# Expert weights in units of four row chunks instead of two

### What does this kernel compute?

```python
D_MODEL, SEQ, N_EXPERTS, TOP_K, D_FF = 1024, 2048, 32, 4, 1024
...
    hid = lax.ragged_dot(xs, w_up, group_sizes) + b_up[e_sorted]
    x_glu = jnp.minimum(hid[:, 0::2], SWIGLU_LIMIT)
    x_lin = jnp.clip(hid[:, 1::2], -SWIGLU_LIMIT, SWIGLU_LIMIT)
    act = x_glu * jax.nn.sigmoid(SWIGLU_ALPHA * x_glu) * (x_lin + 1.0)
    out = lax.ragged_dot(act, w_down, group_sizes) + b_down[e_sorted]
    out = out * gate.reshape(-1)[order][:, None].astype(out.dtype)
    y = jnp.zeros_like(ht).at[tok].add(out)
```

### Which lines change?

A unit holds four row chunks instead of two, so a pair has two units instead of four, each load and each split is twice as large, and there are half as many. The raw buffers are four units instead of eight, the same bytes; as many pairs are held ahead as before. What stood beside the second to fourth unit of a pair is put beside the first or second, on every engine. `ahead`, `loaded`, `held`, `load`, `unit`, `free_bank` and `gate` keep their text and follow `KU`, `PARTS` and `HELD`; ScalarE's gates of the block before stay at its pairs 0 and 1.

```diff
@@ -1753,10 +1753,10 @@
 
     PAIR = 2 * P
     UP, PAIRS = 2 * FF // PAIR, (2 * FF + D) // PAIR
-    KU = 2
+    KU = 4
     PARTS = KD // KU
     UNITS = PAIRS * PARTS
-    AHEAD, RAWS = 4, 8
+    AHEAD, RAWS = 4, 4
     HELD = AHEAD * PARTS
     CHUNKS = FF // P
     BIAS_ROWS = E * CHUNKS // P
@@ -2029,9 +2029,7 @@
                     split(*ahead(b, n, 0))
                     squash(b, n, width)
                     split(*ahead(b, n, 1))
-                    split(*ahead(b, n, 2))
                     split_a(b, n, width)
-                    split(*ahead(b, n, 3))
                 following = Block(act, b + 2)
                 with following.tile(0):
                     split_x(following, 0, used.after(b, UP * PARTS))
@@ -2044,13 +2042,11 @@
                 for n in range(UP, PAIRS):
                     split(*ahead(b, n, 0))
                     take_down(b, n, 0, width)
-                    split(*ahead(b, n, 1))
-                    take_down(b, n, 1, width)
-                    split(*ahead(b, n, 2))
                     if n < UP + 2:
                         with following.tile(n - UP + 1):
                             split_x(following, n - UP + 1, used.after(b, UP * PARTS))
-                    split(*ahead(b, n, 3))
+                    split(*ahead(b, n, 1))
+                    take_down(b, n, 1, width)
                     if n == PAIRS - 2:
                         with now.tile(0):
                             gate(now, 0, 0)
@@ -2137,17 +2133,15 @@
                     split(*ahead(b, n, 0))
                     open_lin(b, n, width)
                     weigh_glu(b, n, width)
+                    multiply(b, n, width)
                     split(*ahead(b, n, 1))
-                    multiply(b, n, width)
-                    split(*ahead(b, n, 2))
                     split_a(b, n, width)
-                    split(*ahead(b, n, 3))
                 with following.tile(0):
                     split_x(following, 0)
                 for n in range(UP, PAIRS):
                     for m in range(PARTS):
                         split(*ahead(b, n, m))
-                        if m == 2 and n < UP + 2:
+                        if m == 0 and n < UP + 2:
                             with following.tile(n - UP + 1):
                                 split_x(following, n - UP + 1)
                     if n == UP + 1:
@@ -2220,7 +2214,7 @@
                     for m in range(PARTS):
                         if n == 0 and m == 1:
                             before = Block(pe, b, PRIOR)
-                        if n == 0 and m == 2:
+                        if n == 1 and m == 0:
                             before.load(LIVE)
                         if n == 2 and m == 0:
                             now = Block(pe, b + 1, PRIOR)
@@ -2236,15 +2230,15 @@
                             unit(b, n, m, x_hi, x_lo, width)
                         else:
                             unit(b, n, m, a_hi, a_lo, width)
-                        if n == 0 and m == 3:
+                        if n == 1 and m == 0:
                             turn_y(before, 1, 0, y_taken.after(b, 0))
                             turn_y(before, 1, 1, y_taken.after(b, 0))
-                        if n == 1 and m == 2:
+                        if n == 1 and m == 1:
                             turn_y(before, 1, 2, y_taken.after(b, 0))
-                        if n == PAIRS - 2 and m == 1:
+                        if n == PAIRS - 2 and m == 0:
                             turn_y(now, 0, 0, y_taken.after(b, 4))
                             turn_y(now, 0, 1, y_taken.after(b, 4))
-                        if n == PAIRS - 1 and m == 1:
+                        if n == PAIRS - 1 and m == 0:
                             turn_y(now, 0, 2, y_taken.after(b, 4))
                     if UP - 1 <= n < UP + 2:
                         turn_x(following, n - UP + 1)
```

### What did one profiled run look like?

The page is one execution under the profiler, slowest core; times in us unless marked ns, Lnnn a source line. Parts: engine busy times, 40 slices in busy tenths (PEclk is TensorE's granted clock), DMA queues, the critical chain, the costliest instruction groups (busy, mean ns, idle before and its releaser), DMA issues. The chain is left out here.

```text
span 5156.7 us, 98426 instructions
## 1 busy us (share of the span) xinstructions
PE 4866.7 (94%) x31318; PEld 4470.1 (87%) x31319; DVE 2492.6 (48%) x4946; ACT 2044.4 (40%) x3890; POOL 551.2 (11%) x451
## 2 busy tenths in 40 slices
PE   6999999999688869989979999999999999999998
PEld 5888888888576757878879999999999999999997
DVE  4000000000189974335566666666666666565654
ACT  4111111111145552222245555555555555555553
POOL 0000000000044530001310000000101101010100
PEclk8999999999888889999989999999999999999999
DMA  3221212121322224444456666666667676565654
GB/s 120 73 72 70 76 63 81 65 81 56 113 98 106 106 114 157 146 148 159 123 170 210 209 204 193 203 207 205 203 197 210 182 213 203 173 195 170 194 170 113
DMA packets 551648, 753.99 MB, mean 146 GB/s; under 512 B 54544, under 2 KB 457744, under 8 KB 545424
## 3 DMA queue, kind: packets, MB, share of 16 engines
q1 hardware_dynamic: 525760, 666.37, 39.3%
q0 software_dynamic: 25808, 86.59, 7.0%
HBM read 605.94 MB, written 146.87 MB: 146 GB/s over the span
## 5 line engine op out<-in xcount | busy, mean ns | idle before, releaser
L2070 DVE TENSOR_TENSOR e_wlo<-e_raw,e_whi 128x512 fp32r<-128x512 f32 x1552 | 1053.6, 687 | 553.3 <-ACT e_whi L1970 524.9
L2197 PE MATMUL e_acc<-e_xhi,e_whi 128*128 128x256 f32 (+3 forms) x4096 | 1198.5, 293 | 2.6 <-DVEq L2125 2.6
L2199 PE MATMUL e_acc<-e_xlo,e_whi 128*128 128x256 f32 (+3 forms) x4096 | 1194.9, 292 | 0.0
L2198 PE MATMUL e_acc<-e_xhi,e_wlo 128*128 128x256 f32 (+3 forms) x4096 | 1190.2, 291 | 0.0
L1970 ACT CAST e_whi<-e_raw 128x512 fp32r<-128x512 f32 x1552 | 952.9, 648 | 182.7 <-DMA e_raw<-in_w_up 137.2
L2198 PEld LDWEIGHTS e_acc<-e_xhi,e_wlo 128*128 128x128 f32 x4096 | 776.4, 190 | 0.0
L2197 PEld LDWEIGHTS e_acc<-e_xhi,e_whi 128*128 128x128 f32 x4096 | 771.9, 188 | 3.1 <-issue 3.0
L2199 PEld LDWEIGHTS e_acc<-e_xlo,e_whi 128*128 128x128 f32 x4096 | 770.8, 188 | 0.0
L253 PE MATMUL p_acc<-p_hi,hT_hi 128*128 128x512 f32 (+1 forms) x1920 | 734.4, 383 | 14.8 <-DVE p_lo L351 14.8
L254 PE MATMUL p_acc<-p_lo,hT_hi 128*128 128x512 f32 (+1 forms) x1920 | 734.1, 382 | 0.0
L255 PE MATMUL p_acc<-p_hi,hT_lo 128*128 128x512 f32 (+1 forms) x1920 | 734.0, 382 | 0.0
(11 more groups left out here) (308 smaller groups left out, 6001.2 us busy)
## 6 DMA issues: line engine op xcount, KB each, us to landing
e_raw<-in_w_up SPq DMA_DIRECT2D x1040, 256.0 KB
e_raw<-in_w_down SPq DMA_DIRECT2D x512, 256.0 KB
z<-p_z SPq DMA_DIRECT2D x224, 256.0 KB, 2.0
p_raw<-in_w_in SPq DMA_DIRECT2D x112, 256.0 KB
b_gates<-z SPq DMA_DIRECT2D x16, 1536.0 KB, 7.0
oT<-x_oT SPq DMA_DIRECT2D x16, 1024.0 KB, 3.9
b_raw<-oT SPq DMA_DIRECT2D x16, 1024.0 KB
x_z<-z SPq DMA_DIRECT2D x16, 896.0 KB, 4.6
```

The lines of the kernel that those rows point to most:

```text
L2070: dve.tensor_tensor(held(w_lo, u), loaded(u), held(w_hi, u).bitcast(F32), ALU.subtract).then_inc(lo_made.sem, 1)
L2197: pe.matmul(out, whi, hi[:, k, 0:width], start=k == 0, stop=False)
L2198: pe.matmul(out, wlo, hi[:, k, 0:width], start=False, stop=False)
L2199: mm = pe.matmul(out, whi, lo[:, k, 0:width], start=False, stop=k == KD - 1)
```

### How long did it take before?

| | |
|---|---|
| median of 3 runs | 5161.95 us (5159.36 to 5164.67) |
| profiled execution, span from first to last instruction | 5156.7 us |
| TensorE busy | 4866.7 us, 94% |
| VectorE busy | 2492.6 us, 48% |
| ScalarE busy | 2044.4 us, 40% |
| low part of a unit (L2070, 128x512) | 1552 times, mean 687 ns |
| high part of a unit (L1970, 128x512) | 1552 times, mean 648 ns |
| loads of a unit, 256 KB | 1040 up, 512 down |
| 8 transposes of one tile of tokens (L2165, in the chain) | 0.87 us |
| first expert matmul in the chain | 2620.71 us |

### What was predicted before the run?

It took TensorE, busy without a break for 600 us in the experts' stage, as the limit. To 5162 it added 16 x 0.95 = 15 us, and named 2 and 1 us more; it wrote 5177, shaded to 5175, range 5160 to 5192.

### What happened to the run time?

Run time went up by 0.92%.

The changed kernel takes 5208.81 us (5205.9 to 5213.71, 4 runs) against 5160.65 us (median of 4 runs, the three of the table ahead of the change and one more): 1.0092 times the time before, 95% interval 1.0079 to 1.0105. That is 48 us slower; 5175 was predicted, and the range ended at 5192. The profiled execution of the kernel after is its slowest: the spans of the two traces, 5156.7 and 5210.5 us, lie 54 us apart, so losses read from them add up to some 5 us more than the medians show.

The account below looks back on a forecast made before the run.

Parts of the forecast that it names:

- 15, 2 and 1 us: Losses in some 16 blocks of width 256 (16 x 0.95), in the next widths, and at the start with its coarser first pair.
- Fewer loads, waits and splits win nothing: Experts' stage: they relieve ScalarE, VectorE and the queue, but TensorE is busy without a break, with no gap to win back.
- The bank at the start of a block, 0.6 us each: Later gates and wider splits free the second bank near 3505.9; pair 2 wants it near 3505.3: about 0.6 us lost.
- The activation's low part in pair 8, 0.35 us each in 16 blocks: Step from up to down: VectorE's chain takes about 4.2 us against a deadline of 3.95, about 0.35 us lost with the semaphore.
- 2 us more in the next widths: Both stalls hit mainly the blocks of width 256; the next widths add only 2 us in all.
- The start, 1 us: At the start, where the first pair is split more coarsely, 1 us is lost.
- None of them sets the end: Experts' stage: ScalarE, VectorE and the queue are relieved, but TensorE is the limit, so none of the three decides the time.

### Why was the prediction wrong?

- **Direction: right, size too small.** It forecast 5175 us with a range to 5192; measured were 5208.8. The main cause is the late transposes of the earlier block's outputs. With them alone put back to the end of pair 0 (the third tile a quarter of a pair earlier than in the kernel before), units still four chunks wide, the kernel took 5176.4 us: 32 of the 48 us. With the activation's high and low parts also made ahead of the second weight split in pair 7, it took 5162.3 us, even with the kernel before (ratio 1.0001, 0.9991 to 1.001). The two changes of order are the whole loss, within that interval.
- **The sum.** The terms of the forecast, 15, 2 and 1 us, give 5180 us; it wrote 5177 and shaded that to 5175. The slip is small beside the 34 us by which the forecast missed.
- **"Fewer loads, waits and splits win nothing": right.** VectorE's splits fell by 107 us and ScalarE's by 96, and with both orders changed the time is that of before. TensorE had no gap to fill: the kernel before ran 4998 matmuls in 600 us without a break.
- **The bank at the start of a block, 0.6 us each: right in place, and nearly in size in blocks of width 256.** The gates start half a pair later, the wide splits stand behind them, and the linear bank comes 0.44 us late there. The forecast had the bank free at 3505.9 us and wanted at 3505.3; its own terms add up to 3505.7, which is 0.4 us late. By the starts of the matmuls 0.69 us are lost, more than the idle time, and the forecast did not count that. With units of two chunks and the same late transposes these blocks lost nothing.
- **The activation's low part in pair 8, 0.35 us each in 16 blocks: right in place, low in size and count.** In a block of width 256 it was 0.43 us idle, 0.69 us by the starts of the matmuls, and 24 blocks had it, those of width 272 too. With the activation's parts made ahead of the second split of pair 7 and nothing else changed, the kernel took 5197.5 us, 11.4 less; on top of the transposes put back, the same edit gave 14.2.
- **"2 us more in the next widths": this step failed.** The nine periods around the blocks of width 272 lost 28 us in the trace. The prediction followed the late gates to the bank and stopped; they also hold the record table. GpSimd copies the records out of their buffer after the last gate, SyncE waits for that between the weight loads of pairs 5 and 6, and the loads behind it began 3.4 us later. In one such block the DMA stands idle for 10 us (share 0.00), then runs full with weights and gathered tokens together (1.03 to 1.09), as it also did before the change, but later in the block; ScalarE waits up to 6.7 us for weights needed only pairs later, and VectorE's reads of the banks, behind those splits in program order, stop TensorE. With SyncE's wait for the records and their load moved behind the loads of pair 7 and nothing else changed, the kernel took 5191.3 us and the 28 us were 8.3. That edit also puts the gathers behind those loads, so how much is the hold and how much the sharing of the DMA stays open. Late transposes with units of two chunks cost 13.2 us in the same periods, so lateness costs there by itself, and units of four chunks about double it.
- **The start, 1 us.** The trace has 2.9 us up to the middle of the first block. The kernel with units of two chunks and late transposes was also 3.3 us behind there, though its units are those of the kernel before, and the other runs with units of four had 4.2 to 5.4, so traces differ by as much as the term and it is not settled.
- **"None of them sets the end", said of ScalarE, VectorE and the queue: true of their busy time, false of their order.** DMA was busy 0.67 of the time from 3200 to 3800 us of the kernel before, yet a hold of 3.4 us could not be made up in the blocks of width 272. Holds of 3.5 us in blocks of width 256 and 2.9 us in those of width 304 cost no such stops: the periods lost 1.38 us in the first, all of it in the two short stalls at the bank and at the activation's low part, and about 0.3 us in most of the second.

### What carries over to other kernels?

When an operation moves by a fraction of a stage, follow everything that waits for it on every engine, through to the engine that issues the loads: when its program waits for one small thing, it holds all the large transfers behind it, as SyncE's did here. When units are made coarser, the places between them become fewer, so what is moved to the next place moves late; move it to the earlier one, and put the short operation that TensorE waits for ahead of the long split. Compare the slack at such a place with the doubled duration of one split, and not with the busy share of the engine.

### What did the runs show of the hardware?

- A short stall cost TensorE more than its idle time: after 0.43 us of idle the next matmul's record was 0.38 us long instead of 0.28 and its successor started 0.22 us later instead of 0.12, 0.69 us lost in all. Ends of matmul records are modelled, so the sum goes by the starts.
- In one block of width 272 of the kernel after, TensorE worked 0.88 of the 4 us from 4171 to 4175, and its granted clock, 1.00 until then, was 0.50 from 4175 to 4177, that is 1.2 instead of 2.4 GHz. Matmuls started 0.23 us apart instead of 0.125 for 3.6 us, so this stall cost about 1.6 us more. Around the blocks of width 272 the granted clock fell in two places of that trace (3850 to 3855 and here); by windows of 1 us that is 3.4 of the 28 us. In the same blocks it fell nowhere in the traces with the transposes put back alone or the records load moved alone, and in four places, 8.5 us, in the trace with the activation's parts moved alone. Windows of the block (stretch, busy us and count of PE, PEld, DVE, ACT, POOL; granted clock, DMA share, GB/s):

```profile
4171.00:4174.00 3.00, 0.64 (x3) 0.42 (x3) 1.87 (x4) 1.44 (x2) 0.00 (x0) 1.00 1.10 280
4174.00:4175.00 1.00, 0.24 (x2) 0.24 (x3) 1.00 (x3) 0.00 (x0) 0.00 (x0) 1.00 1.08 226
4175.00:4177.00 2.00, 2.00 (x10) 2.00 (x10) 0.60 (x3) 1.26 (x2) 0.47 (x1) 0.50 1.05 370
4177.00:4179.00 2.00, 2.00 (x12) 2.00 (x12) 2.00 (x4) 1.31 (x3) 1.08 (x1) 0.65 1.12 218
4179.00:4181.00 2.00, 2.00 (x18) 2.00 (x17) 1.88 (x4) 1.29 (x2) 0.00 (x0) 1.00 0.72 132
```

The Trainium skill (TensorE: Matmul & The Clock Gate, "Part 1: The HAM clock gate") says that the throttled clock is the default and that activity releases it; the trace agrees, with 0.50 after the stall and 1.00 again from 4179 on under steady matmuls.
